# First loads of an encoder kernel put into one queue, in the order of their use

## The edit

SyncE now issues all of the first loads. Pieces 0 and 1 come in two halves of 256 KB each, and their halves are split and waited for one by one. The order is: first half of piece 0, block 0 of x, first half of piece 1, blocks 1 to 3, both second halves, blocks 4 to 7, the first 424 of the 857 columns of the tables (212 KB), the mask, pieces 2 and 3, the rest of the tables, the distances, and piece 4. TensorE waits for the tables ahead of the first convolution taps and no longer ahead of the first tile. It runs 14 matmuls on zeros and not 20. The negated attention sinks, which come from the rest of the tables, are computed after the first norm.

```diff
-WARM_AT_START, WARM_IN_CONV, WARM_IN_NORM, WARM_IN_TURNS = 20, 9, (18, 18, 18, 11, 11), 2
+WARM_AT_START, WARM_IN_CONV, WARM_IN_NORM, WARM_IN_TURNS = 14, 9, (18, 18, 18, 11, 11), 2
...
+HALVED, HALF = 2, KT // 2
 LOW_COUNT = {True: [0], False: [0]}
 for _p in range(N_PIECES):
     for _v in (True, False):
-        LOW_COUNT[_v].append(LOW_COUNT[_v][-1] + (low_on_vector(_p) == _v))
...
+        def piece_lo(p):
+
+            if p < HALVED:
+                return half_lo, HALVED + p + 1
+            return w_lo[low_on_vector(p)], LOW_COUNT[low_on_vector(p)][p + 1]
...
-            for p in range(N_PIECES):
-                if p == 2:
-                    for k in range(1, KT):
-                        load_x(k)
+            def load_half(p, h):
+                c = slice(h * HALF * P, (h + 1) * HALF * P)
+                sp.dma_start(raw[:, p, c], w_dram[p, :, c]).then_inc((raw_landed, second_half_landed)[h][p], 16)
+
+            load_half(0, 0)
+            load_x(0)
+            load_half(1, 0)
+            for k in range(1, HALF):
+                load_x(k)
+            load_half(0, 1)
+            load_half(1, 1)
+            for k in range(HALF, KT):
+                load_x(k)
+            sp.dma_start(tab[:, 0:C_FFN], tab_dram[:, 0:C_FFN]).then_inc(tables_landed, 16)
+            sp.dma_start(mask[:], mask_dram).then_inc(mask_landed, 16)
+            for p in range(HALVED, N_PIECES):
+                if p == RAW:
+                    sp.dma_start(tab[:, C_FFN:], tab_dram[:, C_FFN:]).then_inc(rest_landed, 16)
+                    sp.dma_start(dist[:], dist_dram).then_inc(dist_landed, 16)
                 if p >= RAW:
-                    q = p - RAW
-                    sp.wait_ge(w_lo[low_on_vector(q)], LOW_COUNT[low_on_vector(q)][q + 1])
+                    sp.wait_ge(*piece_lo(p - RAW))
                 n = piece_width(p)
                 sp.dma_start(raw[:, p % RAW, 0:n], w_dram[p, :, 0:n]).then_inc(raw_landed[p % RAW], 16)
-                if p == 0:
-                    load_x(0)
...
-            pool.dma_start(tab[:], tab_dram).then_inc(tables_landed, 16)
-            pool.dma_start(mask[:], mask_dram).then_inc(mask_landed, 16)
-            pool.dma_start(dist[:], dist_dram).then_inc(dist_landed, 16)
...
                             wait_bank(g + j)
-                            wait_piece(p + j)
+                            if p >= HALVED:
+                                wait_piece(p + j)
+                    if p < HALVED and k % HALF == 0:
+                        pe.wait_ge(half_lo, HALVED * (k // HALF + 1))
...
             stay_warm(WARM_AT_START)
-            pe.wait_ge(tables_landed, 16)
...
                         tile(G_PW1 + j, [(B_PW1 + j, 0, KT)], TG, x_at(0, TG))
+                if c == 1:
+                    pe.wait_ge(tables_landed, 16)
...
-            high(0)
+            def half_high(p, h):
+                c = slice(h * HALF * P, (h + 1) * HALF * P)
+                act.wait_ge((raw_landed, second_half_landed)[h][p], 16)
+                act.activation(WH[:, p, c], raw[:, p, c], ACT.Copy).then_inc(half_hi, 1)
+
             for k in range(KT):
+                if k % HALF == 0:
+                    half_high(0, k // HALF)
+                if k == HALF:
+                    half_high(1, 1)
                 act.wait_ge(x_landed[k], 16)
                 act.activation(XH[:, k, :], XR[:, k, :], ACT.Copy).then_inc(x_hi, 1)
                 if k == 0:
-                    high(1)
+                    half_high(1, 0)
             for p in range(2, LEAD):
                 high(p)
...
+            act.wait_ge(rest_landed, 16)
             projection(1, B_PW2)
...
-            low(0)
+            def half_low(p, h):
+                c = slice(h * HALF * P, (h + 1) * HALF * P)
+                dve.wait_ge(half_hi, HALVED * h + p + 1)
+                dve.tensor_tensor(WL[:, p, c], raw[:, p, c], WH[:, p, c].bitcast(F32), ALU.subtract).then_inc(half_lo, 1)
+
             for k in range(KT):
+                if k % HALF == 0:
+                    half_low(0, k // HALF)
+                if k == HALF:
+                    half_low(1, 1)
                 dve.wait_ge(x_hi, k + 1)
                 dve.tensor_tensor(XL[:, k, :], XR[:, k, :], XH[:, k, :].bitcast(F32), ALU.subtract).then_inc(x_lo, 1)
                 if k == 0:
-                    low(1)
+                    half_low(1, 0)
             dve.wait_ge(tables_landed, 16)
-            dve.tensor_scalar(sink_neg[:], tab[:, C_SINK:C_SINK + NH], -1.0, None, ALU.mult).then_inc(sink_negated, 1)
...
+            dve.wait_ge(rest_landed, 16)
+            dve.tensor_scalar(sink_neg[:], tab[:, C_SINK:C_SINK + NH], -1.0, None, ALU.mult).then_inc(sink_negated, 1)
             projection(1, G_PW2, B_PW2, T, PAD)
```

More of the change, by code:

```diff
@@ L140 @@
     for _v in (True, False):
-        LOW_COUNT[_v].append(LOW_COUNT[_v][-1] + (low_on_vector(_p) == _v))
+        LOW_COUNT[_v].append(LOW_COUNT[_v][-1] + (_p >= HALVED and low_on_vector(_p) == _v))
 def build_program(nc):
@@ L215, in build_program @@
         raw_landed = [sem(f"raw_landed{i}") for i in range(RAW)]
+        second_half_landed = [sem(f"second_half_landed{i}") for i in range(HALVED)]
         x_landed = [sem(f"x_landed{i}") for i in range(KT)]
@@ L219, in build_program @@
         dist_landed = sem("dist_landed")
+        rest_landed = sem("rest_of_tables_landed")
         out_stored = sem("out_stored")
         w_hi = sem("piece_hi")
+        half_hi = sem("half_piece_hi")
+        half_lo = sem("half_piece_lo_by_vector")
         w_lo = {True: sem("piece_lo_by_vector"), False: sem("piece_lo_by_pool")}
@@ L356, in low @@
                     n = piece_width(p)
-                    pool.wait_ge(w_hi, p + 1)
+                    pool.wait_ge(w_hi, p + 1 - HALVED)
                     pool.tensor_tensor(WL[:, p % RING, 0:n], raw[:, p % RAW, 0:n],
@@ L462, in wait_piece @@
             def wait_piece(p):
-                v = low_on_vector(p)
-                pe.wait_ge(w_lo[v], LOW_COUNT[v][p + 1])
+                pe.wait_ge(*piece_lo(p))
             def wait_bank(g):
@@ L984, in low @@
                     n = piece_width(p)
-                    dve.wait_ge(w_hi, p + 1)
+                    dve.wait_ge(w_hi, p + 1 - HALVED)
                     dve.tensor_tensor(WL[:, p % RING, 0:n], raw[:, p % RAW, 0:n],
```

## The program it belongs to

```
h = x @ w_pw1 + b_pw1
a, gate = jnp.split(h, 2, axis=-1)
h = a * jax.nn.sigmoid(gate)
h = depthwise_conv(h, w_dw, b_dw)
h = jax.nn.silu(layer_norm(h, g_n, b_n))
return h @ w_pw2 + b_pw2
```

## Where the time went without the edit

| what | number |
|---|---|
| median time of 3 runs | 809.95 us |
| profiled execution | 808.55 us, span of its slowest core 806.2 us |
| spans of the 8 cores | 795.1 to 806.2 us |
| TensorE busy | 777.4 us (96% of the span) |
| VectorE, ScalarE, GpSimd busy | 430.4, 424.1, 428.4 us |
| a weight piece | 512.0 KB |
| a block of x | 227.0 KB, 8 of them |
| tables, mask, distances | 428.5, 227.0, 220.5 KB |

### Its profile

The page is one execution under the profiler, slowest core; times in us unless marked ns, Lnnn a source line. Parts: engine busy times, 40 slices in busy tenths (PEclk is TensorE's granted clock), DMA queues, the critical chain, the costliest instruction groups (busy, mean ns, idle before and its releaser), DMA issues. The chain is left out here.

```text
span 806.2 us, 11482 instructions; the slowest of 8 cores (795.1 to 806.2 us)
## 1 busy us (share of the span) xinstructions
PE 777.4 (96%) x4227; PEld 690.3 (86%) x4227; DVE 430.4 (53%) x964; ACT 424.1 (53%) x753; POOL 428.4 (53%) x300
## 2 busy tenths in 40 slices
PE   6989999999999999999999999999999989999997
PEld 4867787479879999999999999979855969999995
DVE  3687869762373433433433010143586668888664
ACT  4565656543254444544444222244667569888553
POOL 1697876745386445555445545536700465555551
PEclk8998888788899999999999999999999999999999
DMA  8421121004204433333433333323600427877771
GB/s 258 140 54 52 53 78 54 26 27 131 78 12 146 121 116 105 105 128 108 120 111 96 121 118 100 121 79 91 197 27 1 158 103 256 246 258 236 235 236 35
DMA packets 28199, 95.40 MB, mean 118 GB/s; under 512 B 3158, under 2 KB 5206, under 8 KB 28144
## 3 DMA queue, kind: packets, MB, share of 16 engines
q1 hardware_dynamic: 27936, 93.78, 37.5%
q0 software_dynamic: 208, 0.90, 0.4%
HBM read 93.98 MB, written 0.68 MB: 117 GB/s over the span
## 5 line engine op out<-in xcount | busy, mean ns | idle before, releaser
L358 POOL TENSOR_TENSOR w_lo<-raw_pieces,w_hi 128x1024 fp32r<-128x1024 f32 x138 | 325.2, 2360 | 259.9 <-ACT w_hi L723 259.6
L723 ACT ACTIVATE w_hi<-raw_pieces 128x1024 fp32r<-128x1024 f32 (+1 forms) x178 | 183.8, 1035 | 87.6 <-PE bank L482 52.9
L480 PE MATMUL bank<-x_hi_lo,w_hi 128*128 128x424 f32 (+1 forms) x504 | 186.6, 370 | 0.0
L481 PE MATMUL bank<-x_hi_lo,w_hi 128*128 128x424 f32 (+1 forms) x504 | 185.5, 368 | 0.0
L482 PE MATMUL bank<-x_hi_lo,w_lo 128*128 128x424 f32 (+1 forms) x504 | 185.1, 367 | 0.0
L485 PE MATMUL bank<-x_hi_lo,w_hi 128*128 128x332 f32 x413 | 113.8, 348 | 0.3 <-POOL x_hi_lo L418 0.3
L480 PEld LDWEIGHTS bank<-x_hi_lo,w_hi 128*128 128x128 f32 x504 | 98.9, 196 | 4.1 <-issue 0.2
L481 PEld LDWEIGHTS bank<-x_hi_lo,w_hi 128*128 128x128 f32 x504 | 99.0, 196 | 3.8 <-issue 0.2
L482 PEld LDWEIGHTS bank<-x_hi_lo,w_lo 128*128 128x128 f32 x504 | 98.8, 196 | 3.5
L486 PE MATMUL bank<-x_hi_lo,w_lo 128*128 128x166 f32 x413 | 99.5, 241 | 0.0
L485 PEld LDWEIGHTS bank<-x_hi_lo,w_hi 128*128 128x128 f32 x413 | 78.0, 189 | 2.3 <-issue 1.7
(11 more groups left out here) (113 smaller groups left out, 1212.8 us busy)
## 6 DMA issues: line engine op xcount, KB each, us to landing
raw_pieces<-pieces SPq DMA_DIRECT2D x162, 512.0 KB, 3.9
raw_pieces<-pieces SPq DMA_DIRECT2D x16, 384.0 KB, 3.3
x_now<-x_t SPq DMA_DIRECT2D x8, 227.0 KB, 11.6
y_t<-x_now SPq DMA_DIRECT2D x8, 83.0 KB, 2.6
tables_sb<-tables POOLq DMA_DIRECT2D x1, 428.5 KB, 9.3
mask_sb<-token_mask POOLq DMA_DIRECT2D x1, 227.0 KB, 10.3
dist_sb<-distance POOLq DMA_DIRECT2D x1, 220.5 KB, 11.0
```

The lines of the kernel that those rows point to most:

```text
L358: pool.tensor_tensor(WL[:, p % RING, 0:n], raw[:, p % RAW, 0:n], WH[:, p % RING, 0:n].bitcast(F32), ALU.subtract).then_inc(w_lo[False], 1)
L480: pe.matmul(out, wh, x[:, 0], start=first, stop=False)
L481: pe.matmul(out, wh, x[:, 1], start=False, stop=False)
L723: act.activation(WH[:, p % RING, 0:n], raw[:, p % RAW, 0:n], ACT.Copy).then_inc(w_hi, 1)
```

## On the chip

The edit cost 0.59% of the run time.

The changed kernel took 815.56 us, the median of 28 runs, against 810.98 us for the kernel before beside it (28 runs). The ratio is 1.0059 with a 95% interval of 1.0038 to 1.0079: slower by 0.6%, about 4.8 us, where 4.8 us less was forecast. The profiled execution took 809.16 us, with a span of 807.4 us on its slowest core, core 3 again.

What follows compares the result with a forecast made beforehand. The prediction took loads to bound the first 25 us, with piece 2 then setting the end. The convolution starting about 5 us earlier, through serial stages, was to take 4.8 us off, giving 805.2 us, range 802.0 to 808.5.

Steps and rivals of the forecast that it cites:

- TensorE's start: First matmuls: with 739 KB ahead, landing about 6.5 us, TensorE begins near 7.7 us instead of 13.00.
- Piece 2 as the next limit: Second channel block: piece 2 lands at 17.6 us instead of 19.12, ready at 21.1; block starts 4.3 us earlier.
- The way to a slower time that the prediction named: Smaller rows and the mask hold piece 2 until 24 us; second block begins 2 us later than before, time 812 us.
- The sigmoid: Behind the split of piece 3: comes at about 20.2 us instead of 25.57 us.
- so the convolution on VectorE and GpSimd starts about 5 us earlier: After the sigmoid: its earlier time lets the convolution on VectorE and GpSimd start about 5 us earlier.
- the mean rate of the stage: Loads ahead of piece 2: at 287 GB/s, 437 KB less are worth 1.6 us.
- Bytes and clock: Experiments' rivals: 436 KB ahead of piece 4, about 1.6 us; clock TensorE loses after 2.54 us idle before its second block.
- From there the stages are serial, and I expect 4.8 us off the end: From the convolution's start to the kernel's end: serial stages carry the roughly 5 us lead through as 4.8 us.

## Afterwards

### Why the prediction was wrong

The prediction was 805.2 us, a gain of 4.8 us; the kernel took 815.56 us, where the kernel before beside it took 810.98 us (ratio 1.0059, about 4.8 us more). The main cause is the place of the distances, a table that layer 1 reads: a transfer of 83 rows, put into the queue of the weight pieces ahead of piece 4, ran as 83 packets in single file for 9.8 us, held up piece 4, and with it ScalarE's copy of the first gated block, from 28.22 us in the kernel before to 32.06 us. Moved alone into the old kernel, this transfer cost as much as the whole change (817.14 us against 810.18, ratio 1.0068); cut into 80 and 3 rows at the same place of the changed kernel, it cost nothing (808.15 us, ratio 0.9974 with an interval of 0.9929 to 1.002).

The time is that of the slowest core, and the mean granted clock of the cores differs. The cores that kept 0.975 or more compare the kernels without that difference:

| kernel | median span of these cores | core spans |
|---|---|---|
| before | 796.3 us | 100 |
| changed | 802.5 us | 108 |
| before, with the distances alone moved into the queue of the pieces | 801.4 us | 24 |
| changed, distances as 80 and 3 rows | 796.2 us | 50 |
| changed, ScalarE's first copy put ahead of the split of piece 4 | 796.3 us | 56 |
| changed, distances issued by GpSimd again | 794.7 us | 20 |

Each of the three ways to take the distances out of the copy's path takes the loss away. The distances alone bring 5.1 of the 6.2 us on these cores; what brings the rest was not isolated.

- **TensorE's start was read rightly.** The estimate had it begin near 7.7 us instead of 13.00; it began at 7.45 us on core 3, the slowest core of both profiles. The 14 matmuls on zeros left a gap of 0.17 us ahead of it.
- **Piece 2 as the next limit was read rightly.** Forecast: landed at 17.6 us, split by 21.1 us. Measured on core 3: ScalarE took it at 17.20 us, TensorE's second channel block began at 20.73 us; on the other cores that block began up to 1.9 us later. The way to a slower time that the prediction named, piece 2 held until 24 us, did not come about; the loss came by a path that it had not named.
- **The sigmoid was read rightly**, forecast at about 20.2 us and measured at 20.04 us.
- **The first step that failed: "so the convolution on VectorE and GpSimd starts about 5 us earlier".** Between VectorE's product with the sigmoid (the gated block) and the convolution ScalarE copies that block, and in its program the split of piece 4 stands ahead of that copy. The sum followed pieces 2 and 3 and never asked for piece 4. The product came 5.47 us earlier (21.77 us), the convolution 3.83 us later (32.62 us for 28.79). With the copy ahead of the split the kernel took 809.67 us, and ScalarE copied at 23.87 us though it took piece 4 only at 30.26 us.
- **Why piece 4 could not be read from the sum of KB:** the prediction took the transfers at the mean rate of the stage, 287 GB/s, by which the 220.5 KB of the distances are 0.8 us. The distances took 9.8 us, about 23 GB/s. In the kernel before the same bytes, issued by GpSimd, went as 42 packets within 3.1 us. The Trainium skill, page "DMA: Bandwidth & Descriptors", section "Why a DMA increments its semaphore by 16 and not by 1", has the rule: a transfer issued by SyncE uses the largest number of engines up to 16 that divides the size of the slowest dimension on both of its sides, and a transfer issued by GpSimd can be spread in another way. 83 is prime, which by that rule leaves one engine. The traces agree: 9.8 us in single file with 83 rows, 2.9 us with 80 and 3, where 80 divides by 16 (ScalarE then took piece 4 at a median of 22.7 us over the eight cores, instead of 30.2), and behind the distances a stretch in which the transfers took 6.8% of the time of 16 engines, about one of them.
- **Bytes and clock were not the cause of the loss.** With 80 and 3 rows the bytes and their order stayed, and the loss went. Behind TensorE's idle time ahead of its second block (2.54 us on core 3) the granted clock fell on some cores and not on others, and the loss did not follow it: in the changed kernel cores 1 and 6 kept a granted clock of 1.00 from 18 to 28 us and took 802.4 and 802.5 us, core 0 fell to 0.50 (1.2 GHz) and took 803.0 us. In the old kernel with the distances moved there is no such idle time, and the loss is there.
- **From 3.8 to 4.8 us.** On core 0 the first copy came 4.15 us later than before (32.77 us for 28.62) and the eighth and last 5.52 us later (138.05 for 132.53). Between them the windows of core 0 show a lower granted clock (the column ahead of the DMA share), first before, then after:

```profile
60.00:80.00 20.00, 18.79 (x87) 15.49 (x86) 16.30 (x32) 12.36 (x23) 15.38 (x14) 1.00 0.19 54
```

```profile
60.00:80.00 20.00, 17.72 (x68) 14.53 (x69) 15.62 (x28) 11.41 (x21) 15.08 (x14) 0.84 0.19 57
```

  That the late start brought this about is argued from the trace, not isolated by a run.
- **The second step that failed: "From there the stages are serial, and I expect 4.8 us off the end".** Even with the distances spread over 80 and 3 rows the lead did not reach the end. On the six cores of that kernel's profile whose mean granted clock was 0.975 or more, the first copy came at 25.19 us (medians) against 28.24 in the kernel before, 3.05 us earlier; the eighth came at 132.24 us against 132.48, 0.24 us earlier; and the table above has no gain at the end for this kernel (796.2 us for 796.3). On cores 1 and 7 it was gone at the second copy (35.84 us for 36.02 and 36.84 for 36.27), where TensorE's granted clock was 0.50 from 24 to 28 us, behind 3.41 and 4.55 us of idle time.
- **What stays open.** The 2.0 us by which the median of that kernel lies below the one beside it are not clear of noise, as the interval includes no gain. Where the lead goes on the other cores, between the second and the eighth copy, was not isolated.

### What to carry to other kernels

Before a load is moved into a hardware queue that others stand in, look at its row count: here 83 rows, a prime number, ran in single file and held up the piece behind them for some 7 us, however few their bytes; 80 and 3 rows did not. When one wait is shortened, follow each engine in its program order to the next transfer it waits for; here an in-order wait for a piece that TensorE did not need yet stood ahead of the copy that everything needed. Cutting such a load into a part of 16 n rows and a small rest took the loss away here, and so did taking the copy out of the wait; putting the load behind the pieces that are needed sooner would be another way, not tried here. And before a lead at the start is counted as a gain at the end, follow it through the stages in between: with the loss mended, the lead of 3 us was gone at the eighth block.

### What was not expected of the hardware

The distances, 225,760 bytes, took 9.8 us as one transfer of 83 rows issued by SyncE, 2.9 us as 80 and 3 rows in the same place, and 3.1 us issued by GpSimd, which also made other packets of them (5440 bytes instead of 2720). One transfer in single file did not stop its queue: while it ran, 19 to 29.4 us, the DMA still moved 210 GB/s in the mean, and by the packets' times only the last 8 of piece 4's 128 packets came behind it. And when the distances were issued by GpSimd at the start of the changed kernel, ScalarE took piece 2 at a median of 19.2 us over the eight cores instead of 18.3; that the distances beside it are the reason was not isolated.
